# A carried row and alternating key order in place of an accumulated correction, with a reordered load stream

### What is the reference?

```
h = modulate(rmsnorm(x, norm1_g), shift1, scale1)        # shift, scale, gate: silu(c) @ ada_w + ada_b
u, q, k, v = split(h @ w_in)                             # 512 columns each
y_pool = pool_mixer(u, ...)                              # trailing means of 2, 4, 8, 16 positions, a map per group
# 8 heads of 64 on rmsnorm(q), rmsnorm(k); stick-breaking attention, strictly causal:
z = q @ k.T / sqrt(64)
log_1m = where(causal, log_sigmoid(-z), 0)
later = cumsum(log_1m, reverse=True) - log_1m            # over the keys between this one and the query
a = exp(where(causal, log_sigmoid(z) + later, -inf))
o = rmsnorm(a @ v, attn_out_g)
x = x + gate1 * (concat([y_pool, o]) @ w_out)
x = x + gate2 * ffn(modulate(rmsnorm(x, norm2_g), shift2, scale2))   # gated, with a causal conv of width 3
```

### What was edited?

Odd blocks hold their keys in reverse order, and the triangular matrix alternates between two forms, so that the edge row of a block (row 0 or row 127) is summed into every exponent of that block. ScalarE keeps the edge row of the scores (`edge_scores`); after the exponents VectorE takes from it the block's total loss as a carried row (`carries`) and adds it to the same row of the next block's loss (`add_carry`). These operations act on 32 partitions. `later`, its split and its two matmuls are gone. The scores of a block wait for the carried row of the block before.

The load stream is reordered: the first modulation chunk goes ahead of the first x block, the parameters ahead of both, `x_own` one load later relative to `x` 2 and `ada` 1, the value weights later, the row tiles `xr` 0 to 4 earlier, and `x` 5 to 7 earlier among the modulation chunks; `xr` 5 to 7 get two slots of their own. The orders on TensorE, ScalarE and VectorE are rearranged with it: the first keys don't wait for `x_own`, and the pooling inputs are spread ahead of the scores of block 0.

```diff
-TAB = (("headavg", P), ("tri", P), ("keep", Q), ("invcnt", GROUPS * Q))
+TAB = (("headavg", P), ("tri0", P), ("tri1", P), ("keep", Q), ("invcnt", GROUPS * Q))
...
-    s = [("x", 1), ("ada", 0), ("wk", 0), ("x", 2), ("ada", 1), ("ada", 2), ("wk", 1), ("x", 3), ("ada", 3), ("x", 4),
-         ("ada", 4), ("wk", 2), ("ada", 5), ("wv", 0), ("ada", 6), ("wk", 3), ("ada", 7), ("wv", 1), ("ada", 8), ("wv", 2),
-         ("ada", 9), ("wv", 3)]
-    s += [("ada", n) for n in range(10, 2 * KT)] + [("q", j) for j in range(KT // 2)]
-    s += [("xr", 0), ("xr", 1), ("xr", 2)] + [("u", g) for g in range(GROUPS)] + [("xr", 3), ("xr", 4)]
-    s += [("ada", n) for n in SUMS_IN[0]] + [("x", 5), ("xr", 5), ("x", 6)]
-    s += [("ada", n) for n in SUMS_IN[1]] + [("x", 7), ("xr", 6), ("xr", 7)]
+    s = [("ada", 0), ("x", 1), ("wk", 0), ("x", 2), ("ada", 1), ("ada", 2), ("wk", 1), ("x", 3), ("ada", 3), ("x", 4),
+         ("ada", 4), ("wk", 2), ("ada", 5), ("ada", 6), ("wk", 3), ("ada", 7), ("wv", 0), ("ada", 8), ("wv", 1), ("ada", 9),
+         ("wv", 2), ("ada", 10), ("wv", 3), ("xr", 0)]
+    s += [("ada", 11), ("xr", 1), ("ada", 12), ("xr", 2), ("ada", 13), ("xr", 3), ("ada", 14), ("xr", 4), ("ada", 15)]
+    s += [("q", j) for j in range(KT // 2)] + [("u", g) for g in range(GROUPS)] + [("x", 5)]
+    s += [("ada", n) for n in SUMS_IN[0][:2]] + [("x", 6)] + [("ada", n) for n in SUMS_IN[0][2:]] + [("xr", 5), ("xr", 6)]
+    s += [("ada", n) for n in SUMS_IN[1][:2]] + [("x", 7)] + [("ada", n) for n in SUMS_IN[1][2:]] + [("xr", 7)]
...
+            elif chunk[0] == "xr" and chunk[1] >= EARLY:
+                j = W_SLOT + KT + GROUPS + chunk[1] % 2
...
+            def edge_scores(b):
...
+                for g in range(NU):
+                    if b:
+                        act.wait_ge(s_carry, NU * (b - 1) + g + 1)
+                    a_.activation(z_edge[edge(b), uc(g)], zps(g)[edge(b), :], ACT.Identity,
+                                  scale=c_("edge", b % 2, b % 2 + 1)[edge(b), :]).then_inc(s_zedge, 1)
...
+            def add_carry(b, g):
...
+                rows = edge(b - 1)
+                dve.wait_ge(s_lossown, NU * (b - 1) + g + 1)
+                v_.tensor_tensor(loss[rows, uc(g)], loss[rows, uc(g)], carry[rows, uc(g)],
+                                 ALU.subtract).then_inc(s_loss, 1)
...
+            def carries(b):
...
+                rows = edge(b)
                 for g in range(NU):
...
+                    dve.wait_ge(s_e, NU * b + g + 1)
...
+                    dve.wait_ge(s_attn, NU * b + g + 1)
+                    v_.scalar_tensor_tensor(out=carry[rows, uc(g)], in0=zps(g)[rows, :],
+                                            scalar=c_("edge", b % 2, b % 2 + 1)[rows, :], in1=z_edge[rows, uc(g)],
+                                            op0=ALU.mult, op1=ALU.subtract).then_inc(s_carry, 1)
...
                     if b:
                         pe.wait_ge(s_attn, NU * (b - 1) + g + 1)
+                        pe.wait_ge(s_carry, NU * (b - 1) + g + 1)
...
-                    mm = add(zps(g), tri, loss[:, uc(g)])
-                    if b:
-                        pe.wait_ge(s_laterlo, NU * (b - 1) + g + 1)
-                        add(zps(g), negones[:, :], later_hi[:, uc(g)])
-                        mm = add(zps(g), negones[:, :], later_lo[:, uc(g)])
-                    mm.then_inc(s_e, 1)
+                    add(zps(g), tris[b % 2], loss[:, uc(g)]).then_inc(s_e, 1)
...
             for k in range(KT):
                 for b in range(VALUES_FIRST):
                     values(b, k)
-            for k in range(KT):
-                queries(k)
             for k in range(3):
                 values(3, k)
             shift_row(0)
-            for k in range(3, 6):
+            for k in range(3, KT):
                 values(3, k)
+            for k in range(6):
+                queries(k)
+            shift_row(1)
+            for k in range(6, KT):
+                queries(k)
+
+            pe.wait_ge(s_vraw, 3)
+            pooled_input(0)
             query_means()
-            for k in range(6, KT):
-                values(3, k)
+            pooled_input(1)
             turn_keys(0)
-            for k in range(2):
-                values(4, k)
-
-            pe.wait_ge(s_setup, 5)
+            pooled_input(2)
+            pe.wait_ge(s_setup, 4)
             pe.wait_ge(s_qpad, 4)
             scores(0)
-            shift_row(1)
-            for k in range(2, KT):
+            for k in range(KT):
                 values(4, k)
             exponents(0)
             turn_keys(1)
-
-            pe.wait_ge(s_vraw, 3)
-            for g in range(GROUPS):
-                pooled_input(g)
+            pooled_input(3)
```

More of the change, by code:

```diff
@@ L182, in hybrid_layer @@
         zbuf = lambda name, j, dt=F32: at(name, [P, HEADS * Q], dt, z_at + HEADS * Q * 4 * j)
-        soft, loss, later, attn = zbuf("soft", 0), zbuf("loss", 1), zbuf("later", 2), zbuf("attn", 3)
-        later_hi, later_lo = zbuf("later_hi", 6, F32R), zbuf("later_lo", 7, F32R)
+        soft, loss, carry, attn = zbuf("soft", 0), zbuf("loss", 1), zbuf("carry", 2), zbuf("attn", 3)
+        z_edge = zbuf("z_edge", 6)
         ring += [at(f"w_key{j}", [P, CH], F32, z_at + 4 * CH * j) for j in range(KT // 2)]
@@ L188, in hybrid_layer @@
         ring += [x_buf(f"w_u{g}", g, [P, CH], F32) for g in range(GROUPS)]
+        ring += [at(f"rows{j}", [P, CH], F32, z_at + 4 * HEADS * Q * 4 + 4 * CH * j) for j in range(2)]
         qsq = at("qsq", [P, PAIRS * Q], F32, z_at)
@@ L217, in bc @@
             return ap.unsqueeze(axis).broadcast_to(shape)
-        ident, headavg, tri = c_("ident"), c_("headavg"), c_("tri")
+        ident, headavg, tris = c_("ident"), c_("headavg"), (c_("tri0"), c_("tri1"))
         def sem(name):
@@ L320, in zps, with edge @@
             return ps[:, Z0 + g, 0:b - a]
+        def edge(b):
+            return slice(P - 32, P) if b % 2 else slice(0, 32)
         def unit_ps(kind, b):
@@ L362, in _ @@
             sp.dma_start(c_row[:, :], cb).then_inc(s_cb, 16)
+            sp.dma_start(par_sb[:, :], par).then_inc(s_par, 16)
             n_w = 0
@@ L372, in _ @@
                         sp.wait_ge(*done)
+                if chunk == ("xr", EARLY):
+                    sp.wait_ge(s_shv, KT)
                 if chunk[0] == "u":
@@ L381, in _ @@
                 sp.dma_start(ring[j][:, :], src).then_inc(s_ring[j], 16)
-                if chunk == ("ada", 0):
-                    sp.dma_start(par_sb[:, :], par).then_inc(s_par, 16)
-                if chunk == ("wk", 0):
+                if chunk == ("ada", 1):
+                    sp.dma_start(x_own[:, :, :], xo).then_inc(s_xo, 16)
+                if chunk == ("ada", 7):
                     sp.dma_start(first_sb[:, :], first).then_inc(s_first, 16)
-                if chunk == ("x", 2):
-                    sp.dma_start(x_own[:, :, :], xo).then_inc(s_xo, 16)
-                if chunk == ("ada", 12):
+                if chunk == ("ada", 11):
                     sp.dma_start(tab2_sb[:, :], tab2).then_inc(s_tab2, 16)
[L390 to L393, removed]
+                if chunk == ("ada", 13):
+                    sp.dma_start(tab_sb[:, 0:3 * P], tab[:, 0:3 * P]).then_inc(s_avg, 16)
+                if chunk == ("u", 3):
+                    sp.dma_start(tab_sb[:, 3 * P:], tab[:, 3 * P:]).then_inc(s_tab, 16)
                 if chunk == ("out", 0):
@@ L552, in key_squares @@
                 if b == 1:
-                    act.wait_ge(s_setup, 5)
+                    act.wait_ge(s_setup, 4)
                 if b >= 2:
@@ L578, in softlog @@
                     a_.activation(soft[:, uc(g)], zps(g), ACT.Abs).then_inc(s_abs, 1)
+                if b + 1 < NB:
+                    edge_scores(b)
                 for g in range(NU + 1):
@@ L602, in _ @@
             x_high(2)
+            wk_high(1)
             x_high(0)
-            wk_high(1)
+            own_squares()
             wk_high(2)
             x_high(3)
-            own_squares()
             wk_high(3)
             x_high(4)
-            wk_high(4)
-            wk_high(5)
+            for k in range(4, 7):
+                wk_high(k)
             own_rstd()
-            wv_high(0)
-            wk_high(6)
-            wv_high(1)
             wk_high(7)
-            for k in range(2, 6):
+            for k in range(KT):
                 wv_high(k)
@@ L620, in _ @@
                 key_raw(b)
-            wv_high(6)
-            wv_high(7)
-            for k in range(KT):
[L624 to L627, removed]
-            row_rstd(0)
-            query_squares()
+            own_tile(0)
+            own_tile(1)
+            row_rstd(0)
+            own_tile(2)
+            own_tile(3)
+            row_rstd(1)
+            own_tile(4)
+            row_rstd(2)
+            own_tile(5)
+            own_tile(6)
+            own_tile(7)
+            for b in range(VALUES_FIRST):
+                value_raw(b)
             shift_row(0)
```

(156 more changed lines are left out.)

20 lines of the change are left out of this document (3 added, 17 removed).

### What does the profiler show before the change?

The page is one execution under the profiler, slowest core; times in us unless marked ns, Lnnn a source line. Parts: engine busy times, 40 slices in busy tenths (PEclk is TensorE's granted clock), DMA queues, the critical chain, the costliest instruction groups (busy, mean ns, idle before and its releaser), DMA issues.

```text
span 341.5 us, 5372 instructions; the slowest of 8 cores (330.8 to 341.5 us)
## 1 busy us (share of the span) xinstructions
PE 303.5 (89%) x1945; PEld 264.3 (77%) x1945; DVE 231.4 (68%) x445; ACT 164.8 (48%) x367; POOL 54.3 (16%) x42
## 2 busy tenths in 40 slices
PE   0179999999997796969999996999999999999994
PEld 0048888896796575757888794989999999999993
DVE  0587589954537786769879612269999896656655
ACT  4343354236763574753764744255354534543540
POOL 2000000000006400000000000029958480000001
PEclk9999999999999899898999999899999999999999
DMA  7999975467936708394558999879999979998001
GB/s 191 313 337 347 339 242 162 162 218 215 261 148 200 232 0 306 124 316 160 207 184 248 300 314 398 283 279 315 304 342 331 357 269 326 328 348 343 3 0 62
DMA packets 23929, 83.78 MB, mean 245 GB/s; under 512 B 2656, under 2 KB 3680, under 8 KB 23904
## 3 DMA queue, kind: packets, MB, share of 16 engines
q1 hardware_dynamic: 23904, 83.46, 74.0%
HBM read 82.92 MB, written 0.52 MB: 244 GB/s over the span
## 4 chain that ended last, share of the span: by engine, by line
PE 71%; DMA 10%; DVE 8%; ACT 6%; issue 3%; SPq 1%; DVEq 0%; ACTq 0%
PE ps L1113 22%; PE ps L1097 12%; PE ps L1346 9%; PE ps L1122 7%; PE ps L1123 7%; PE ps L1124 7%; DMA ring<-w 7%; DMA x_own<-xo 3%; PE ps L1193 3%; DVE ring L738 2%; PE ps L1357 1%; ACT attn L592 1%; ACT later_hi L598 1%; ACT ring L515 1%; DVE later L840 1%
## 5 line engine op out<-in xcount | busy, mean ns | idle before, releaser
L1113 PEld LDWEIGHTS ps<-h,ring 128*128 128x128 f32 x672 | 78.2, 190 | 1.7
L1113 PE MATMUL ps<-h,ring 128*128 128x130 f32 x672 | 78.4, 274 | 0.0
L738 DVE SCALAR_TENSOR_TENSOR ring<-ring,c_row 128x1024 f32<-128x1024 f32 x40 | 49.0, 1244 | 9.8 <-DMA ring<-w 9.8
L1122 PE MATMUL ps<-wk_hi,x_hi 128*128 128x512 f32 x64 | 28.8, 450 | 21.1 <-DVE wk_lo L754 14.1
L443 POOL TENSOR_TENSOR ring<-ring,c_act 128x1024 f32<-128x1024 f32 x8 | 19.2, 2403 | 113.8 <-DVE h L1017 113.8
L1059 DVE TENSOR_TENSOR wd_lo<-ring,wd_hi 128x1024 fp32r<-128x1024 f32 x22 | 33.7, 1530 | 4.2 <-ACT wd_hi L714 4.2
L1122 PEld LDWEIGHTS ps<-wk_hi,x_hi 128*128 128x128 f32 x64 | 13.5, 211 | 27.1 <-DVE wk_lo L754 15.3
L1122 PE MATMUL ps<-wv_hi,x_hi 128*128 128x512 f32 x64 | 26.3, 411 | 2.6 <-DVE k_rows L783 2.6
L697 ACT ACTIVATE cgate<-ps,params 128x128 f32<-128x128 f32 x22 | 10.1, 457 | 37.3 <-PE ps L1113 34.7
L1123 PE MATMUL ps<-wk_lo,x_hi 128*128 128x512 f32 x64 | 27.4, 427 | 0.0
L1037 DVE SCALAR_TENSOR_TENSOR cgate<-ps,params,cgate 128x128 f32<-128x128 f32 x44 | 15.3, 349 | 17.4 <-ACT cgate L697 16.6
(11 more groups left out here) (151 smaller groups left out, 586.0 us busy)
## 6 DMA issues: line engine op xcount, KB each, us to landing
ring<-w SPq DMA_DIRECT2D x126, 512.0 KB, 9.0
ring<-xr SPq DMA_DIRECT2D x8, 512.0 KB, 7.6
ring<-xb SPq DMA_DIRECT2D x7, 512.0 KB, 8.9
w_key<-w SPq DMA_DIRECT2D x4, 512.0 KB, 9.5
w_value<-w SPq DMA_DIRECT2D x4, 512.0 KB, 11.3
w_u<-w SPq DMA_DIRECT2D x4, 512.0 KB, 10.0
x_own<-xo SPq DMA_DIRECT2D x1, 584.0 KB, 11.3
c_row<-cb SPq DMA_DIRECT2D x1, 512.0 KB, 5.2
```

The costliest lines, as they stand in the source:

```text
L738: v_.scalar_tensor_tensor(out=src, in0=src, scalar=1.0, in1=c_row[:, :], op0=ALU.mult, op1=ALU.mult, accum_out=mod_sum[:, n:n + 1]).then_i ...
L1113: mm = t_.matmul(dst, raw(chunk, k), moving(k), start=(k == 0), stop=(k == KT - 1))
L1122: t_.matmul(dst, hi, w_hi[:, k, :], start=(k == 0), stop=False)
```

### How fast was the old version?

| what | value |
|---|---|
| time, median of 3 | 342.35 us |
| profiled execution: time, span of the slowest core | 343.59 us, 341.5 us |
| spans of the cores | 330.8 to 341.5 us |
| mean granted TensorE clock of the cores | 0.977 to 0.995 |
| busy: TensorE, VectorE, ScalarE | 303.5 us (89%), 231.4 us (68%), 164.8 us (48%) |
| chain that ended last, by engine | TensorE 71%, DMA 10%, VectorE 8%, ScalarE 6% |
| one `ada_sum` on VectorE, mean (x40) | 1244 ns |
| one `loss` operation on VectorE, mean (x24) | 513 ns |

### What happened to the run time?

Slower: a run takes 2.0% more time than it did.

The changed kernel took 348.28 us (median of 4 executions; the lowest 347.79), the kernel before 342.68 us beside it. The ratio is 1.0203, with a 95% interval of 1.0154 to 1.0251.

What follows compares the result with a forecast made beforehand. TensorE was taken to bound most of the span, but blocks 1 to 3 of attention to hold 20.6 us of waiting. The terms -5 - 9 - 2 + 2 + 2 = -12 us gave 330 us, range 320 to 339 us.

Steps and rivals of the forecast that it cites:

- About half of the 20.6 us of waiting in blocks 1 to 3 returns, 9 us: Attention blocks 1 to 3: x 5 early and late row tiles no longer blocking the ring save 9 of 20.6 us waiting.
- 1.0 us less exponents in each of seven blocks, 5 us of it at the end: TensorE's exponents: dropping two correction matmuls per unit saves 1.0 us in seven blocks, 7 us, some 5 reaching the end.
- The carry costs about 2 us between the exponential and the next scores and ahead of the pooling maps: Between exponential and next scores, and in block 6 ahead of the pooling maps, the carry adds about 2 us.
- The first keys no longer wait for x_own, 2 us: At the start: first keys freed from x_own, whose load holds the chain for 11.27 us, gain 2 us.
- Query weights wait for the slots of row tiles, 2 us: Query weights 1 and 3 wait for ring slots of row tiles that ScalarE reads late, adding 2 us.
- The strongest way to a slower kernel: Carry waits behind VectorE's modulation sums every block; late query weights stall TensorE, its clock falls: 347 us; chance of slower 0.06.

### Why was the prediction wrong?

The prediction was 330 us, 12 us faster; the kernel took 348.28 us against 342.68, 2% slower (ratio 1.0203, interval 1.0154 to 1.0251).

**The main cause.** The reordered load stream makes the in-order queue stand until VectorE has split x block 6, which VectorE's order puts behind the carried rows of block 1. On the slowest core of the changed kernel the queue issues nothing from 110 to 122 us, VectorE then waits 7.75 us for modulation chunks ahead of the loss of block 2, and TensorE idles 6.40 us. With x 6 and x 7 loaded into places outside the ring, and nothing else changed, block 2 fell from 21.1 to 16.6 us (17.1 in the kernel before), the mean span of the cores with a granted clock of 0.96 or more from 341.6 to 336.7 us, and the ratio from 1.0203 to 1.0040. The second cause is in block 6: the pooling maps stand behind the carried rows in VectorE's order, though they need nothing of them. Making them first gave back 2.2 us by itself, and 2.8 us on top of the first cure. With both cures the kernel is 0.6% faster than before (ratio 0.9939, 0.9891 to 0.9987), a small difference, and far from the 12 us forecast.

**"About half of the 20.6 us of waiting in blocks 1 to 3 returns, 9 us": this step failed.** On average over the cores these blocks took 52.3 us before and 51.9 us after, so 0.4 us returned. (The 57.5 us from which the 20.6 was worked out was the slowest core's; by the average the waiting was 15.4 us.) TensorE's wait of 4.62 us for x 5 did go, but one of 6.40 us came in block 2. The prediction saw that x 7 waits for the split of x 6 with chunks behind it, and gave it no price. Read to its end, VectorE's order put that split behind the carried rows, so behind the exponential of block 1, which ends at about 120 us; three more waits follow from that. That the carries themselves were not the trouble is shown by the carried row alone on the old load stream and orders, whose block 2 took 15.0 us against 21.1. With x 6 and x 7 outside the ring blocks 1 to 3 took 45.9 us: 6.4 us returned. The carried row alone on the old loads and orders took 48.8 us there (four cores), so by these averages the reordering itself brings about 3 us once the queue no longer stands, an estimate, and not 9.

**"1.0 us less exponents in each of seven blocks, 5 us of it at the end": the removal was right, its worth too high.** The exponents of block 5 took 2.17 us where block 4 had 2.72 us before. That is 0.55 us less, not 1.0. And blocks 4 and 5 together took 24.4 us after and 24.6 before, since more steps now stand before the exponents: with ScalarE's copies of the edge rows moved behind the soft logs the two blocks took 23.1 us. The carried row alone, on the old loads and orders, gained 3.4 us up to the scores of block 6, and lost 4.7 us in block 6.

**"The carry costs about 2 us between the exponential and the next scores and ahead of the pooling maps": right in kind, mis-sized.** Block 6 grew from 11.8 to 16.9 us on average. The larger part, 3.2 us, is the place of the maps (13.7 us with them first). The other 1.9 us lie ahead of the exponents, where the traces show two chains that end together, 6.9 us after the scores on most cores in place of 4.3: the loss with its edge copies and added carry, and TensorE's own work, which idles 2.3 us for value rows that VectorE makes behind three modulation sums, now behind the carried rows of block 5. Shortening the first alone, by moving the edge copies, did not shorten the block (17.3 us), which fits; that moving the sums as well would do it was not run.

**"The first keys no longer wait for x_own, 2 us": nothing came.** The first weight split waits for modulation chunk 2 instead, which stays on the chain for 14.81 us behind x_own; the keys' steady run begins at 22.69 us, against 22.38 before.

**"Query weights wait for the slots of row tiles, 2 us": right, and made up by block 2.** TensorE idled 2.25 and 0.18 us for them. The scores of block 1 came 3.3 us later on average, but by block 2 the kernels were level. Whether the late start costs time once the other waits are gone, no run shows.

**The strongest way to a slower kernel, the carry waiting behind the modulation sums in every block and TensorE stalling until its clock falls, was put at 347 us.** That this is close to the time is luck: the order was the other way round. The loads of the sums waited behind the carry, in block 2 and not in every block. TensorE's clock did fall there, to 0.50, but in the wait for the loss and not in one for the query weights.

### What carries over to other kernels?

In an in-order load queue with a ring of slots, follow each load back to the instruction that frees its slot, and read where that instruction stands in its engine's own order. A reader that waits for a late event holds all loads behind it, wanted or not. A new operation that waits for another engine delays everything its own engine does after it, so put independent work ahead of it; here that was four pooling maps, 1.35 us together, which cost 3.2 us of block 6, and by the trace three modulation sums too.

### What did the runs show of the hardware?

Operations on 32 partitions were no shorter than like ones on 128: VectorE's `add_carry` on 32x390 took 0.56 us, the loss on 128x390 0.56 us, and the three edge copies of ScalarE (32 partitions) 1.39 us, against 0.50 and 0.83 us for the three absolute values on 128.

A wait of TensorE could cost more than its length. The windows (length, busy time and count of TensorE, its weight loads, VectorE, ScalarE, GpSimd, then the granted clock, DMA share, GB/s) are the exponents of block 0, those of block 2 after the 6.40 us of waiting, and the projection of block 6 after 2.64 us of waiting, all on the slowest core of the changed kernel:

```profile
101.30:103.20 1.90, 1.90 (x8) 1.19 (x8) 0.00 (x0) 0.60 (x1) 0.00 (x0) 1.00 0.99 377
136.90:140.90 4.00, 3.94 (x7) 2.43 (x8) 3.39 (x8) 1.53 (x5) 0.00 (x0) 0.50 0.01 2
...
199.80:205.10 5.30, 5.30 (x35) 5.30 (x34) 0.00 (x0) 0.00 (x0) 0.00 (x0) 0.68 1.00 339
```

The granted clock was 0.50 after the long wait, that is 1.2 of 2.4 GHz, and six matmuls took 3.83 us where they take 1.92 us at 1.00. Behind the 2.64 us the mean was 0.68, and the projection took 5.39 us; this was so on four of the eight cores, and on the others it took 3.74 us behind the same wait. The Trainium skill (TensorE: Matmul & The Clock Gate, section "What's actually happening") names half rate as the idle state of TensorE's clock and full rate as the busy one; the 0.50 and 1.00 here agree.
